# Another order of the matmuls in a seven-product MLP job: both PSUM banks in turn, each weight block twice in a row

**Profiler page.** How to read it: one execution, slowest core, us unless ns; L and a number is a source line. 1 busy time by engine, 2 the same in 40 slices (tenths; PEclk the granted TensorE clock), 3 DMA queues, 4 the chain that set the end, 5 groups by cost and what they waited for, 6 DMA issues and landing times.

```text
span 1443.5 us, 25626 instructions
## 1 busy us (share of the span) xinstructions
PE 1412.1 (98%) x10531; PEld 1345.3 (93%) x10531; DVE 971.1 (67%) x1580; ACT 616.6 (43%) x1081; POOL 374.0 (26%) x361
## 2 busy tenths in 40 slices
PE   7999999999999999999989999999999999999998
PEld 7999888888899988978879999999999999999997
DVE  5544677566755633363258878978697878968797
ACT  6422333333512222242125574456535474356754
POOL 1200011244445300032534313131221313131220
PEclk9999999999999999999999999999999999999999
DMA  7674111122241311146545746464554746464443
GB/s 231 205 205 118 30 30 30 32 76 60 97 131 44 102 30 30 30 153 213 198 125 116 110 89 83 95 90 93 88 88 94 98 92 84 94 90 95 58 61 121
DMA packets 205297, 141.07 MB, mean 98 GB/s; under 512 B 16240, under 2 KB 194608, under 8 KB 204912
## 3 DMA queue, kind: packets, MB, share of 16 engines
q0 software_dynamic: 76128, 64.53, 25.3%
q1 hardware_dynamic: 126864, 70.73, 16.7%
q10 hardware_dynamic: 2192, 4.20, 0.8%
HBM read 126.29 MB, written 14.16 MB: 97 GB/s over the span
## 4 chain that ended last, share of the span: by engine, by line
PE 89%; DVE 7%; issue 2%; POOL 1%; ACT 1%; DMA 0%; SPq 0%; POOLq 0%; DVEq 0%; ACTq 0%
PE ps L2064 14%; PE ps L2066 14%; PE ps L2065 14%; PE ps L372 11%; PE ps L374 11%; PE ps L373 11%; PE ps L1453 4%; PE ps L1842 2%; PE ps L1860 2%; PE ps L1543 1%; PE ps L1569 1%; PE ps L1951 1%; DVE xn L2593 1%; PE ps L1964 1%; DVE wlo L2628 1%
## 5 line engine op out<-in xcount | busy, mean ns | idle before, releaser
L2064 PE MATMUL ps<-tops,whi 128*128 128x264 f32 x1792 | 511.0, 285 | 1.6 <-issue 1.3
L2066 PE MATMUL ps<-tops,wlo 128*128 128x264 f32 x1792 | 509.5, 284 | 0.0
L2065 PE MATMUL ps<-tops,whi 128*128 128x264 f32 x1792 | 508.6, 284 | 0.0
L2064 PEld LDWEIGHTS ps<-tops,whi 128*128 128x128 f32 x1792 | 337.5, 188 | 2.1 <-issue 2.0
L2066 PEld LDWEIGHTS ps<-tops,wlo 128*128 128x128 f32 x1792 | 337.9, 189 | 0.0
L2065 PEld LDWEIGHTS ps<-tops,whi 128*128 128x128 f32 x1792 | 337.7, 188 | 0.1
L994 ACT ACTIVATE whi<-wraw 128x512 fp32r<-128x512 f32 x224 | 140.3, 627 | 208.6 <-PE ps L2066 202.6
L372 PE MATMUL ps<-xhi,whi 128*128 128x352 f32 x624 | 207.9, 333 | 7.2 <-DVE xlo L2145 3.5
L374 PE MATMUL ps<-xhi,wlo 128*128 128x352 f32 x624 | 201.0, 322 | 0.0
L373 PE MATMUL ps<-xlo,whi 128*128 128x352 f32 x624 | 200.7, 322 | 0.0
L2628 DVE TENSOR_TENSOR wlo<-wraw,whi 128x512 fp32r<-128x512 f32 x224 | 153.9, 688 | 18.5 <-ACT whi L994 18.5
(11 more groups left out here) (306 smaller groups left out, 2209.5 us busy)
## 6 DMA issues: line engine op xcount, KB each, us to landing
wraw<-in_w_up POOLq DMA_DIRECT2D x64, 256.0 KB, 4.6
wraw<-in_w_down POOLq DMA_DIRECT2D x64, 256.0 KB, 4.6
wraw<-in_w_up SPq DMA_DIRECT2D x48, 256.0 KB, 2.7
wraw<-in_w_down SPq DMA_DIRECT2D x48, 256.0 KB, 2.8
raw<-in_w_xo SPq DMA_DIRECT2D x16, 512.0 KB
kx<-in_cache_mem_k POOLq DMA_DIRECT2D x16, 512.0 KB, 5.2
raw<-in_w_in SPq DMA_DIRECT2D x14, 512.0 KB
spill<-hT POOLq DMA_DIRECT2D x8, 528.0 KB, 6.8
```

The costliest lines, as they stand in the source:

```text
L2064: pe.matmul(out, w_split(whi, j)[:, k, :], x1, start=k == 0 and i != 1, stop=False, skip_group_check=True)
L2065: pe.matmul(out, w_split(whi, j)[:, k, :], x2, start=False, stop=False, skip_group_check=True)
L2066: mm = pe.matmul(out, w_split(wlo, j)[:, k, :], x1, start=False, stop=k == KH - 1, skip_group_check=True)
```

**Old kernel.**

| what | value |
|---|---|
| median of 3 runs | 1446.36 us (1445.81 to 1449.47) |
| profiled execution | 1445.32 us, span 1443.5 us |
| mean granted TensorE clock | 0.996 |
| TensorE matmul (PE) busy | 1412.1 us, 98% of the span, 10531 instructions |
| TensorE weight load (PEld) busy | 1345.3 us, 93%, 10531 instructions |
| VectorE, ScalarE, GpSimd busy | 971.1, 616.6 and 374.0 us |
| chain of work that ended last | PE 89%, VectorE 7%, issue 2% |
| the MLP's three matmul lines in that chain | 14% each |

**Reference program.**

```python
def sqrelu_mlp(xn, w_up, w_down):
    return jnp.square(jax.nn.relu(xn @ w_up)) @ w_down

# D_MODEL = 1024, D_FF = 4096, float32; 1024 + 32 = 1056 token columns in all
hp = hp + sqrelu_mlp(rms_norm(hp, g_mlp[l]), w_up[l], w_down[l])
hs = hs + sqrelu_mlp(rms_norm(hs, g_mlp[l]), w_up[l], w_down[l])
```

**Modification.** The loop over the two banks (`c`) moves from the outside to the inside. Each weight block is now used for both banks in turn before the next matmul's weights are taken: bank 0 and 1 with high x high, then both with high x low, then both with low x high. The wait for split operands stands once per two `k`, in front of both banks' matmuls.

```diff
                 hi, lo = split_of(ph, i, 0), split_of(ph, i, 1)
-                for c in range(2):
-                    out = ps[:, pair_bank(ph, i, p) + c, 0:QT]
-                    for k in range(KH):
-                        if p == 0 and c == 0 and k % 2 == 0:
-                            pe.wait_ge(s_tlo, split_count(ph, i, k // 2))
-                        x1, x2 = hi[:, k, c * QT:(c + 1) * QT], lo[:, k, c * QT:(c + 1) * QT]
-                        pe.matmul(out, w_split(whi, j)[:, k, :], x1, start=k == 0 and i != 1, stop=False, skip_group_check=True)
-                        pe.matmul(out, w_split(whi, j)[:, k, :], x2, start=False, stop=False, skip_group_check=True)
-                        mm = pe.matmul(out, w_split(wlo, j)[:, k, :], x1, start=False, stop=k == KH - 1, skip_group_check=True)
+                b = pair_bank(ph, i, p)
+                for k in range(KH):
+                    if p == 0 and k % 2 == 0:
+                        pe.wait_ge(s_tlo, split_count(ph, i, k // 2))
+                    for w, x in ((whi, hi), (whi, lo), (wlo, hi)):
+                        for c in range(2):
+                            mm = pe.matmul(ps[:, b + c, 0:QT], w_split(w, j)[:, k, :], x[:, k, c * QT:(c + 1) * QT], start=k == 0 and x is hi and w is whi and i != 1,
+                                           stop=k == KH - 1 and w is wlo, skip_group_check=True)
                 mm.then_inc(s_job, 1)
```

**After the run.** Change in run time: +0.29%.

The changed kernel takes 1450.47 us (1448.60 to 1453.04), the kernel before, run beside it, 1446.40 us (1443.67 to 1449.47). The ratio is 1.0029 with a 95% interval of 1.0022 to 1.0036: slower by about 4.1 us (3.2 to 5.2 us). The loss is small but clear of the scatter, so the forecast of no change was wrong, although 1450.47 us lies inside the stated range and 1.0029 just inside the 0.3% of the forecast.

What follows compares the result with a forecast made beforehand. The prediction took the rate at which TensorE starts matmuls, one every 121.1 ns, as the bound. Its terms, 0 us for matmuls, 0 for loads and at most 1 us for waits, gave no change: 1446 us, range 1436 to 1451 us.

Steps and rivals of the forecast that it cites:

- the forecast of no change: Whole kernel: time stays at 1446 us, with a chance of 0.71 of lying within 0.3%.
- 0 us for matmuls: MLP matmul lines: still 5376 matmuls of the same 264 columns, so the change in their time is 0 us.
- 11 ns a step beyond its 110 ns of columns: Each 121.1 ns matmul step: 11 ns left unexplained at 2.4 GHz, not assigned to bank, weights or instruction.
- The bank as the strongest way to another time: Matmul steps: half the 11 ns gone, 1416 us (faster: 0.18); 2 ns per bank change, 1457 us (slower: 0.11).
- Repeated weights do not pay by themselves: Lines 2064 and 2065: same weights step 0.13 us, new weights 0.11 and 0.12 us; 0 us for loads.
- Waits and the other engines: Job ends and split-row waits: VectorE and ScalarE start as before, idle time near nothing, at most 1 us for waits.

**Why the prediction was wrong.**

The main cause: the changed kernel streams the token operands in another order, and in that order TensorE starts a matmul every 122.4 ns instead of every 121.4 ns. With nothing but the token order changed, the weights and banks left as they were, a job of 24 matmuls took 2941.6 or 2931.7 ns in turn, to 0.1 ns the lengths of the changed kernel, against 2912.5 and 2914.2 ns before. That kernel took 1450.14 us against 1447.04 us, a ratio of 1.0024 (1.0012 to 1.0036).

Point by point:

- **The step that failed** was the term "0 us for matmuls". It took the same number of matmuls of the same 264 columns to mean the same step, and named the change of bank as the only thing that is new between neighbours, though the order of the streamed token blocks is new too. The step was 1 ns longer, and 224 jobs x 23.3 ns make 5.2 us. That is 0.8% of a step, and single starts printed to 0.01 us cannot show it, where the number of matmuls in a long busy stretch (4121 against 4089 in 500 us) can.
- **Of the 11 ns a step beyond its 110 ns of columns**, the prediction left open whether they belong to the bank, the weights or the instruction. It did not list the streamed operand, and that is the one of the three changed sequences that moved the step, while banks and weight loads, each changed alone, left it as it was.
- **The bank as the strongest way to another time.** A price of 2 ns for each bank change would have given 1457 us, and a saving from not adding to the bank just written 1416 us. Neither is seen: with the banks alone in turn at every matmul the ratio was 0.9999 (0.9990 to 1.0008) and the jobs kept their length to 0.1 ns. That the slower time was within the range given was luck, since it has a cause that the prediction did not name.
- **Repeated weights do not pay by themselves** was right, but its evidence was too thin: it rested on four starts printed to 0.01 us, and the single steps before the change run from 116 to 128 ns by their place in the job. With the weights alone in the new order, four equal loads in a row, the ratio was 1.0005 (0.9994 to 1.0016) and the jobs had the lengths of before. The Trainium skill ("TensorE: Matmul & The Clock Gate", section "Step-by-step: what each phase is for") says that the next weights load through a read port of their own while the present matmul streams. The runs here fit that, as the order of the loads left every step as it was, but none of them tests the port.
- **Waits and the other engines** were right too. The idle time before the MLP's matmuls went from 1.6 to 1.5 us, and VectorE and ScalarE were busy 972.1 and 616.5 us instead of 971.1 and 616.6 us. The steps repeat to a nanosecond in every second job, whether VectorE and ScalarE are busy beside them or not, so contention with them is not seen to be the cause.
- **The size.** The steady step gives 5.2 us, the timed runs 4.1 us (3.2 to 5.2 us). Some of it is given back at the MLP's ends, where TensorE waits or runs other matmuls between jobs: around the first seven and the last three jobs the kernel with the banks alone in turn lost about 0.5 us more than the changed one. From the first to the last matmul of the MLP the two kernels with the banks alone or the weights alone reordered took 657.8 us in their traces, the four with the new token order 662.5 us, a difference of 4.7 us.

Not shown is why one order of streamed blocks is quicker than another. It is not the number of changes of token quarter: with one after every three matmuls the jobs took 2900.0 ns and the kernel 0.9966 (0.9953 to 0.9979) of the time before. Nor is it which of the two token buffers is read: successive products use them in turn, and the steps stay the same. Whether the places of the blocks inside a buffer or their sequence counts was not tried. Why every second job is 10 ns longer after the change stays open too. It does not follow the weight buffer, the token buffer or the bank pair, and not the number of the job either: among the first jobs, between two waits, an even job took 2931 ns and the odd one behind it had the long steps, whereas later the even jobs took 2942 ns. So the turn is carried from job to job.

**What to carry to other kernels.**

Where TensorE is busy throughout, count matmuls in a stretch of some hundred microseconds before taking their step as fixed: here the order of the loops inside a job moved it between 120.8 and 122.4 ns. Separate what a reordering changes (banks written, weights loaded, operands streamed) with kernels that change one sequence each and compare single steps between traces. A reordering for the sake of equal weights in a row had nothing to win here, since each matmul kept its own load and the order of the loads left the steps as they were.

**What the runs showed of the hardware.**

- The step of an fp32r matmul depends on the order of the streamed operands: 121.4 ns on average before and 122.4 ns with the token order alone changed, for the same 264 columns, with single steps of 116 to 128 ns that repeat in every second job within a nanosecond. A kernel that changes bank and token quarter every three matmuls has 120.8 ns; there the token order is likely behind it but was not changed alone.
- Writing the two PSUM banks in turn at every matmul costs and gains nothing that these traces show: 2912.5 and 2914.1 ns a job against 2912.5 and 2914.2 ns.
- All of these steps are longer than the columns alone, 264 / 2.4 GHz = 110 ns. The Trainium skill ("TensorE: Matmul & The Clock Gate", section "Back-to-back issue gap") gives N / 2.4 + 2.5 ns for a matmul without its weight load, which is an estimate of 112.5 ns here, and says that a stream of loads and matmuls departs from it. The trace before the change departs from it upwards, with 121.4 ns.
